# Reordering the loads and products of the first stage of a two-mixer decoder layer, with idle matmuls in its waits

### Which function is being tuned?

```python
def layer(x, conv_buf, pool_buf, start_pos, g_pre_mix, w_in, ...):
    h = rmsnorm(x, g_pre_mix)
    p = h @ w_in                      # 6 * 1024 columns: xv | B | C | u | gates
    xv, bg, cg, u = ...               # 1024 columns each
    ya, conv_new = short_gated_conv(xv, bg, cg, conv_buf, w_conv)   # B * causal_conv3(C * xv)
    ya = ya @ w_out_conv
    yb, pool_new = multiscale_pool(u, pool_buf, start_pos, w_pool_group, pool_scale)
    gates = jax.nn.sigmoid(gate_pre + b_gate)
    merged = gates[..., :D_MODEL] * ya + gates[..., D_MODEL:] * yb
    x = x + rmsnorm(merged @ w_o, g_post_mix)
    h2 = rmsnorm(x, g_pre_mlp)
    f = jnp.square(jax.nn.relu(h2 @ w_up)) @ w_down
    return x + rmsnorm(f, g_post_mlp), conv_new, pool_new
```

### Which lines change?

The load queue after the first tile becomes: x1, first weight, x2, second weight, x3, then the two other weights of channel block 0 and the first two of channel block 1, then x4, x5, a weight, x6, a weight, x7. The products follow that order: those of the first four tiles with channel block 1 stand ahead of most of those of tiles 4 to 7. The second tile's normalised copy is written by VectorE instead of ScalarE. A new function `spin` issues matmuls of the identity with itself into a bank that nothing reads, in five places (37, 21, 9, 21 and 21 matmuls).

```diff
--- before.py
+++ after.py
@@ -488,8 +488,8 @@
 
         xload(0, "sp")
         P.dma("act", CS[:, 0:64], cst[:, :], "const")
+        xload(1, "pool")
         wload(1)
-        xload(1, "pool")
         P.memset("pool", CS[:, 64:66], EPS)
         P.memset("pool", IDF[:, :], 0.0)
         P.add("pool", lambda e: e.affine_select(out=IDF[:, :], in_=IDF[:, :], compare_op=ALU.not_equal,
@@ -497,10 +497,9 @@
               reads=[IDF[:, :]], writes=[IDF[:, :]], name="ident")
         P.act(cs(65), cs(64), AF.Sqrt, name="warm")
         P.copy("dve", IDB[:, :], IDF[:, :])
-        for n, xs in ((1, (2, 3)), (1, (4,)), (1, (5,)), (1, (6,)), (1, (7,))):
+        for i, n in ((2, 1), (3, 4), (4, 0), (5, 1), (6, 1), (7, 0)):
+            xload(i, "pool")
             wload(n)
-            for i in xs:
-                xload(i, "pool")
         wload(len(plan))
         P.add("pool", lambda e: e.iota(FAC[:, 4, :], pattern=[[1, 16]], base=1, channel_multiplier=0,
                                        allow_small_or_imprecise_dtypes=True),
@@ -662,12 +661,19 @@
                         _, ss = mean_sq(JUNK, x1[:, i, :])
                         rstd(ss)
                         xn = XN0[i % 2]
-                        if i % 2 == 0:
+                        if i % 2 == 0 or i == 1:
                             P.ts("dve", xn, x1[:, i, :], ss, None, ALU.mult, name="xn")
                         else:
                             P.act(xn, x1[:, i, :], AF.Identity, scale=ss, name="xn")
                         prepped[i] = xn
 
+                    def spin(n):
+                        b = banks.one()
+                        for _ in range(n):
+                            P.mm(PS[:, b, 0:128], IDB[:, :], IDB[:, :], start=True, stop=True, signal=False)
+                        P.mm(PS[:, b, 0:128], IDB[:, :], IDB[:, :], start=True, stop=True)
+                        banks.give(b)
+
                     def hT_of(i):
                         transposes(prepped.pop(i), hT, i * 128, C_GPM)
 
@@ -687,52 +693,57 @@
 
                     XV0, BG0, CG0, U0 = range(4)
                     prep(0)
+                    spin(36)
                     hT_of(0)
                     prep(1)
+                    spin(20)
                     part(0, XV0)
+                    spin(8)
                     hT_of(1)
                     prep(2)
+                    spin(20)
+                    part(1, XV0)
                     part(0, CG0)
-                    part(1, XV0)
                     part(1, CG0)
                     hT_of(2)
                     prep(3)
+                    spin(20)
                     part(2, XV0)
                     part(2, CG0)
+                    for i in range(2):
+                        part(i, BG0)
                     hT_of(3)
                     prep(4)
-                    for i in range(3):
-                        part(i, BG0)
+                    part(2, BG0)
                     for q in (XV0, CG0, BG0):
                         part(3, q)
                     st = seg_head(j, tgs[0], acc[(0, XV0)], acc[(0, CG0)])
+                    seg_tail(j, tgs[0], acc[(0, BG0)], st)
+                    uc = u_head(j, tgs[0], whole(keys[U0], 0))
+                    bx = whole(keys1[XV0], 0)
+                    u_tail(j, tgs[0], uc)
+                    bc = whole(keys1[CG0], 0)
                     hT_of(4)
                     prep(5)
-                    seg_tail(j, tgs[0], acc[(0, BG0)], st)
-                    uc = u_head(j, tgs[0], whole(keys[U0], 0))
+                    st1 = seg_head(j1, tgs[0], bx, bc)
+                    bb = whole(keys1[BG0], 0)
                     for q in (XV0, CG0, BG0):
                         part(4, q)
                     hT_of(5)
                     prep(6)
-                    u_tail(j, tgs[0], uc)
-                    bx = whole(keys1[XV0], 0)
+                    seg_tail(j1, tgs[0], bb, st1)
+                    uc1 = u_head(j1, tgs[0], whole(keys1[U0], 0))
+                    hT_of(6)
+                    prep(7)
+                    u_tail(j1, tgs[0], uc1)
                     for q in (XV0, CG0, BG0):
                         part(5, q)
-                    hT_of(6)
-                    prep(7)
-                    bc = whole(keys1[CG0], 0)
-                    st1 = seg_head(j1, tgs[0], bx, bc)
-                    for q in (XV0, CG0, BG0):
-                        part(6, q)
                     hT_of(7)
-                    bb = whole(keys1[BG0], 0)
-                    seg_tail(j1, tgs[0], bb, st1)
-                    for q in (XV0, CG0, BG0):
-                        part(7, q)
+                    for i in (6, 7):
+                        for q in (XV0, CG0, BG0):
+                            part(i, q)
                     st = seg_head(j, tgs[1], acc[(1, XV0)], acc[(1, CG0)])
-                    uc1 = u_head(j1, tgs[0], whole(keys1[U0], 0))
                     seg_tail(j, tgs[1], acc[(1, BG0)], st)
-                    u_tail(j1, tgs[0], uc1)
                     uc = u_head(j, tgs[1], whole(keys[U0], 512))
                     pend.append(lambda j=j, uc=uc: u_tail(j, tgs[1], uc))
                     pend.append(late_consts)
```

### Where does the old version spend its time?

The page is one execution under the profiler, slowest core; times in us unless marked ns, Lnnn a source line. Parts: engine busy times, 40 slices in busy tenths (PEclk is TensorE's granted clock), DMA queues, the critical chain, the costliest instruction groups (busy, mean ns, idle before and its releaser), DMA issues.

```text
span 1010.5 us, 16187 instructions; the slowest of 8 cores (1008.4 to 1010.5 us)
## 1 busy us (share of the span) xinstructions
PE 979.3 (97%) x5354; PEld 480.6 (48%) x5354; DVE 477.0 (47%) x857; ACT 325.9 (32%) x640; POOL 229.2 (23%) x362
## 2 busy tenths in 40 slices
PE   4999999999899999999999999999999999999997
PEld 4544444444444444444455544555444555544444
DVE  2767874344643431261668888333364444301313
ACT  4522232226633333201333223222574333301111
POOL 7111211114421122023113333111352111120110
PEclk9999999999999999999999999999999999999999
DMA  9999999991592239589856456944208522241242
GB/s 209 174 176 144 122 132 126 117 158 23 97 142 74 75 84 227 168 206 139 201 84 82 55 75 124 242 69 63 32 1 117 93 74 64 74 119 49 70 139 83
DMA packets 46689, 113.75 MB, mean 113 GB/s; under 512 B 7056, under 2 KB 9360, under 8 KB 46352
## 3 DMA queue, kind: packets, MB, share of 16 engines
q0 software_dynamic: 40272, 91.51, 54.6%
q1 hardware_dynamic: 6048, 20.91, 6.6%
q10 hardware_dynamic: 288, 0.30, 0.1%
HBM read 164.20 MB, written 18.49 MB: 181 GB/s over the span
## 4 chain that ended last, share of the span: by engine, by line
PE 88%; DVE 4%; ACT 4%; issue 3%; DMA 1%; DVEq 0%; ACTq 0%; POOL 0%; POOLq 0%
PE PS L135 87%; ACT TM L152 3%; DVE TM L155 2%; DVE AR L155 1%; DVE TM L165 1%; PE PS L139 1%; DMA AR<-x_p 1%; ACT AR L152 0%; ACT STAT L152 0%; DVE STAT L442 0%; DVE AR L165 0%; DVEq L220 0%; ACTq L220 0%; DVE AR L171 0%; POOL WS L126 0%
## 5 line engine op out<-in xcount | busy, mean ns | idle before, releaser
L135 PE MATMUL PS<-AR,WS 128*128 128x512 bf16 (+1 forms) x3664 | 661.0, 342 | 3.7 <-DVE STAT L442 2.1
L135 PEld LDWEIGHTS PS<-AR,WS 128*128 128x128 bf16 x3664 | 324.0, 99 | 331.0 <-issue 7.9
L135 PE MATMUL PS<-WS,AR 128*128 128x512 bf16 (+1 forms) x1392 | 296.3, 374 | 0.0
L152 ACT ACTIVATE TM<-PS 128x512 f32<-128x512 f32 (+3 forms) x252 | 140.3, 570 | 353.7 <-PE PS L135 352.0
L135 PEld LDWEIGHTS PS<-WS,AR 128*128 128x128 bf16 x1392 | 135.7, 98 | 154.5 <-issue 0.4
L155 DVE TENSOR_TENSOR AR<-TM 128x512 bf16<-128x512 f32 (+1 forms) x200 | 123.1, 631 | 139.7 <-ACT TM L152 135.5
L126 POOL DMA_DIRECT2D WS<-wd_bf x96 | 51.6, 538 | 268.2 <-PE PS L135 264.8
L152 ACT ACTIVATE TM<-PS,CS 128x512 f32<-128x512 f32 (+1 forms) x80 | 49.3, 623 | 130.6 <-PE PS L135 109.0
L126 POOL DMA_DIRECT2D WS<-w_in x96 | 51.9, 553 | 162.2 <-PE PS L135 159.4
L442 DVE RECIPROCAL STAT<-STAT 128x1 f32<-128x1 f32 (+1 forms) x54 | 8.7, 161 | 134.1 <-ACT STAT L152 134.0
L155 DVE TENSOR_TENSOR TM<-PS,TM 128x512 f32<-128x512 f32 (+1 forms) x40 | 24.4, 610 | 99.9 <-PE PS L135 99.9
(11 more groups left out here) (60 smaller groups left out, 323.5 us busy)
## 6 DMA issues: line engine op xcount, KB each, us to landing
WS<-w_in POOLq DMA_DIRECT2D x96, 256.0 KB, 9.4
WS<-wd_bf POOLq DMA_DIRECT2D x96, 256.0 KB, 3.0
WS<-w_up POOLq DMA_DIRECT2D x64, 256.0 KB, 7.3
wd_bf<-w_dn POOLq DMA_DIRECT2D x8, 1024.0 KB, 35.2
y_p<-AR SPq DMA_DIRECT2D x15, 512.0 KB, 6.0
AR<-x_p SPq DMA_DIRECT2D x9, 512.0 KB, 17.7
WS<-w_oc POOLq DMA_DIRECT2D x16, 256.0 KB, 17.2
WS<-w_o POOLq DMA_DIRECT2D x16, 256.0 KB, 26.5
```

Source lines behind the costliest of these rows:

```text
L135: return self.add("pe", lambda e: e.matmul(out, lhsT, rhs, start=start, stop=stop), reads=[lhsT, rhs], writes=[out], signal=sig, name="mm")
L152: return self.add("act", lambda e: e.activation(out, in_, func, **kw), reads=rd, writes=wr, name=name)
```

### How long did it take before?

| | |
|---|---|
| time, median of 3 runs | 1013.83 us (1011.87 to 1036.85) |
| the profiled execution's own time | 1011.6 us |
| its span in the profile (slowest core) | 1010.5 us (cores 1008.4 to 1010.5 us) |
| TensorE (PE) busy | 979.3 us, 97% of the span, 5354 matmuls |
| VectorE / ScalarE / GpSimd busy | 477.0 / 325.9 / 229.2 us |
| the chain that ended last, by engine | PE 88%, VectorE 4%, ScalarE 4%, issue 3%, DMA 1% |

### What happened to the run time?

The edit cost 0.61% of the run time.

The kernel became slower by 0.6%: the ratio to the kernel before is 1.0061, with a 95% interval of 1.0044 to 1.0079, some 6.2 us of 1012. The ratios leave out executions, of either kernel, in which the cores of a die ran longer at a lower granted clock. The profiled execution took 1018.55 us, with a span of 1017.5 us on its slowest core. The forecast was 1009.5 us, 1006.0 to 1013.0.

What follows compares the result with a forecast made beforehand. TensorE was taken to bound the kernel nearly everywhere, held up in the first stage by what feeds it. Work done at about 40 us instead of 43.4, 3.5 us sooner, against 1011.9 to 1013.8 us gave 1009.5 us, range 1006.0 to 1013.0.

Steps and rivals of the forecast that it cites:

- Loads at 1.75 us each: Load queue, first stage: 1.75 us a load, so the last tile, 13 loads behind 10.76 us, arrives near 33.5 us.
- From the last tile's arrival near 33.5 us: First stage: normalisation some 3 us, transposes and copy 2, two tiles' products near 3; done at about 40 us, before 43.4.
- 3.5 us sooner, all on TensorE's path: End of first stage: the gain of 3.5 us is all TensorE's; products behind run without a gap, so the end moves along.
- The idle matmuls cost under 1 us and may end the slow pace sooner: First stage, TensorE: 109 added matmuls lie inside waits; some may overrun by under 1 us, and may end the slow pace sooner.
- The way to the other side: First stage: loads take 2.0 to 2.1 us, last tile 3 to 4 us later, TensorE waits; about 1014.5 us, no chance given.

### Why was the prediction wrong?

The forecast was 1009.5 us, 2.4 to 4.3 us faster than before; the kernel became 6.2 us slower.

**The main cause of the slowdown** is the order of work on VectorE that came with the new order of products. The tiles count from 0. A segment is the first four tiles of one channel block; its tails are `seg_tail` (convolution) and `u_tail` (pooling) in the diff, together some 3 us of VectorE. The copy of tile 4's transposes now stands behind both tails of channel block 0, and tile 6's copy behind the convolution's tail of channel block 1; behind each copy stands the reciprocal that the next tile's normalisation needs. Tile 4's transposes were done by 28.9 us, their copy started at 32.31, and TensorE waited 3.21 us for it (1.93 to 3.88 us over the eight cores). In the kernel before, that copy stood ahead of the tails and started at 26.88, right behind its transposes (26.16 to 26.77). With the four tail calls moved behind the last tile's copy, and nothing else altered, the kernel took 1.0011 (1.0001 to 1.0021) of the time before instead of 1.0061: 5.1 of 6.2 us gone (0.0050 x 1012).

**The later tiles feed the same chain.** The new load order brings them later. Tile 4 lands at 24.23 us; its squares stand ahead of the first segment in ScalarE's stream, so that segment's tails began late and held VectorE just when tile 4's copy was due. With that tile loaded three places earlier, and the tails left where the change put them, the ratio was 1.0032, 2.9 us less. Either remedy shortens the one chain, so the two parts need not add up (5.1 and 2.9 make more than 6.2, though the intervals leave that open). The new load order alone, in the kernel before, cost 0.32% (0.19 to 0.44); its slowest core sets that time, and its median core was only 1.2 us late at the first product with the pooling weights. So neither is innocent, and the tails weigh most.

Of the steps of the prediction:

- *Loads at 1.75 us each.* This held: 1.74 us a load from tile 1 to tile 4. The last tile was put near 33.5 us; no tile took more than 22.2 us from issue to landing, and the last was issued from 10.34 to 10.9 us, so it was there by about 33.
- *From the last tile's arrival near 33.5 us: some 3 us of normalisation, 2 us of transposes and copy, 3 us of products, done at about 40 us instead of 43.4.* This is the step that failed. It took ScalarE and VectorE to be free when a tile lands. Tile 7's squares, the start of its normalisation, began at 39.72 us, some 7 us after the tile was there; its transposes began at 44.48, more than 11 us after it instead of 3; and the products of tiles 6 and 7 ran to 49.4. The sum counted TensorE and the queue alone, while the change had also moved what VectorE does between two copies. The sum has a slip as well: its terms make 41.5 us, not 40, so by them the work was 1.9 us sooner and not 3.5. Without the tails in the way the step fails too, by less: with the four tail calls moved, the last transposes began at 40.2 us (median of the cores), where the sum puts them near 36.5, and the time was not below that of the kernel before. The tails account for 5.1 of the some 9 us between 1009.5 and 1018.55 us.
- *3.5 us sooner, all on TensorE's path, so that the end moves along.* The sign was wrong, but the end did move along: by the first product with the pooling weights, a mark behind the stage, TensorE was 6.7 us late (median of the cores), and the kernel ended 6.2 us later.
- *The idle matmuls cost under 1 us and may end the slow pace sooner.* Nothing speaks against the first: without any idle matmuls the change took 1.0068 (1.0053 to 1.0083) of the time before, no less than with them. The second held on most cores: the first transposes took 0.61 instead of 1.01 us on five of eight. It bought nothing: on the profiled cores the idle matmuls win 3.3 us by tile 4, and TensorE then waits 3.21 us there instead of 0.27.
- *The way to the other side, slower loads at 2.0 us and more.* The time came out beyond its 1014.5 us, but not by that way: the loads took 1.74 us each.

**The clock is no cause of its own.** In the change TensorE's granted clock falls behind the waits: a mean of 0.91 from 24 to 43 us and 0.76 from 43 to 50 us, so part of these at the lower level, 1.2 GHz. From 24 to 50 us it read 0.80 to 0.93 over the eight cores. When idle matmuls filled the waits, it read 1.00 there on all eight, and the ratio was 1.0065 (1.0045 to 1.0086): the mark behind the stage came 0.9 us earlier, and the time did not show it. VectorE set when TensorE could go on, and a faster TensorE only waited longer.

The Trainium skill, "TensorE: Matmul & The Clock Gate", section "Loop structure matters more than you think", says that the loop nest decides whether matmuls stay at the fast clock, and that a copy out of PSUM does not end it where the next products follow at once. The traces agree with the first half: with the waits filled by idle matmuls the clock read 1.00 from 24 to 50 us on all eight cores, without them 0.80 to 0.93. The second does not cover this stage, since its next products need the copy: the clock falls behind just those waits (3.21 and 2.71 us).

The Trainium skill, same page, section "Architectural detail: the array is 16× 32×32, not 1× 128×128", calls the queues of ScalarE and VectorE "strict FIFO". The trace agrees: tile 4's copy, ready at 28.9, starts at 32.31, behind 3.1 us of other operations (28.48 to 31.9) that TensorE does not wait for at that point.

What stays open: the 0.11% that remain with the tails moved, and the rest of the distance to the forecast. Tile 6's transposes still wait 2.17 us there. The trace puts this down to ScalarE: the tile's squares (33.30) stand behind the first operations of channel block 1's segment (`seg_head`, the last at 32.68), where the kernel before has them ahead. No run moved these, and both remedies together were not tried.

### What carries over to other kernels?

When products are moved on TensorE, the copies out of PSUM and the elementwise work that belong to them move on VectorE and ScalarE too. Walk those streams in order and ask what stands ahead of each operation that TensorE waits for, and when its own inputs come; put work that nobody waits for behind it. An operation that waits for a load holds up all that stands behind it on its engine, so a tile may be moved back in the load queue only as far as its first use is moved back as well. Filling waits with idle matmuls kept the clock up here, but bought nothing, since another engine set the pace.

### What did the runs show of the hardware?

The granted clock reads 1.00 up to 24 us in the kernel before, though the same eight transposes take 1.01 us there and 0.61 us at 30.87: the column did not show the slow pace at the start, only later falls. The pace behind the early idle matmuls differs between cores: behind 37 in 3.85 us the first transposes took 0.61 us on the profiled core of the change, and over its eight cores 0.61 us on five, 0.90 on one and 1.01 on two; in the run with idle matmuls in the late waits too, the profiled core took 4.11 us for the same 37, still 1.01 us for the first transposes at 8.08, and 0.61 us for the next eight products at 10.75.

Waits of nearly the same length are not followed by the same clock either. With the loads alone reordered, TensorE waits before tile 4's transposes for 0.81 to 3.36 us, by core; from 24 to 32 us the clock read 0.79 on a core that waited 1.91 us and 1.00 on one that waited 2.03. The core with the longest wait, 3.36 us, read 0.65 and was also the slowest: its first product with the pooling weights came 4.3 us behind the median of the kernel before, that of the median core 1.2.
